# A hybrid decoder block on eight cores: last norms of the second sequence inside its attention loop, state space matrices loaded in pieces, scan products on GpSimd, first tile of x loaded alone

## The chip, the cores and the metric

The kernel runs on the eight cores of one Trainium2 chip. Each core computes two of the sixteen sequences by itself; nothing is exchanged between cores. The metric is the device time in microseconds (us) of the slowest core.

## What is computed

One decoder block on x of 16 sequences, 2048 tokens, width 1024:

```python
h = rmsnorm(x, norm_mix_g);  proj = h @ w_in            # q, k, v, u, two gates
outs, lses = for (window, dilation) in ((128, 1), (512, 4), (2048, 16)):
    dilated_group_attention(q, k, v, window, dilation)   # 4 heads of 64 each
attn = sum(softmax(lses) * outs)                          # merge of the three groups
ssm = glu(gelu(diagonal complex state space model of u))  # 32 groups, 64 states each
x = x + (sigmoid(gate0) * (attn @ w_attn_out) + sigmoid(gate1) * ssm) @ w_out
x = x + (silu(h2 @ w_gate) * (h2 @ w_up)) @ w_down        # h2 = rmsnorm(x), d_ff = 2816
out = rmsnorm(x, norm_final_g)
```

## The kernel before, in words

Every engine has its own hand-written list of instructions; semaphores tie them together. A core goes through five stages: attention and state space model of sequence 0 (functions ending in `_b`, with `_a` and `_c` parts woven in), its output projections (`_d`), the same two stages for sequence 1, and the feed-forward network of both (`_ffn`).

**Norm (`_a`).** A tile of 128 tokens of x is loaded into one of four buffers `xst` (`sp_a`), squared and turned into a root on ScalarE (`act_a`, L506 to L513), scaled on VectorE (`dve_a`, L520), transposed on TensorE (`pe_a`, L530) and copied into `h_fm` (`dve_a_evac`, L536). Tiles 0 to 15 are sequence 0, tiles 16 to 31 sequence 1. Tiles 16 to 31 are done during the output stage of sequence 0, at places given by the tables `HOOKS` and `LATER`; the last four (28 to 31) stand between the last output products of that stage (positions (4, 0) to (4, 3) and (5, 0)).

**Attention (`_b`).** A loop of 48 iterations `ix` per sequence: 16 blocks of each attention group. Per iteration TensorE computes the scores (L825 to L833), transposes q and k of the next block (L813), transposes the probabilities of the previous one (L844), projects q, k, v three blocks ahead (L795, L801) and multiplies the previous block's probabilities by v (L861, L862). VectorE takes maxima (L1021) and their negatives (L1027), and copies out of PSUM (L1006 and L1036 or L1038); ScalarE evacuates projections (L922 to L930) and exponentiates (L940); GpSimd applies the rotary embedding (`rope`, L1119 to L1123) and, from iteration 16 on, rescales what the previous group stored (`carry`, L1132, L1136). VectorE adds it (`fold`, L1045). Results of a block go out to `att` in memory from four buffers `ob` (SyncE, L1203), and come back as `st` for the next group, four iterations ahead (L1211). In iteration 0 to 15 of sequence 0 the tiles 4 to 15 of the norm are woven in.

**State space model (`_c`).** A second schedule is laid over the same loop, with times t = 2 ix and 2 ix + 1. `U_AT` places 16 projections to u (L610, weights `wus`), `UT_AT` their transposes (copied by L726), and `TG`, `TY`, `TT` place for each of 8 octets of channels: products with `matg` and tables (L642, L734 to L738), the scan (L711), two products of its result with tables `P1`, `P2` (L720), the output products with `maty` (L660 to L665, then gelu on ScalarE, L692), and transposes back (L742, L697). The octets start at iteration 33 in sequence 0 and 22 in sequence 1. Per octet SyncE loads `matg` and two `tab` (`sp_c_gs`, L758, L762) and `maty` (`sp_c_y`, L767), 384, 2 x 256 and 896 KB, into two sets of buffers. `sp_c_first` loads both sets at once:

```python
for o in range(2):
    sp_c_gs(e, q, o)
    sp_c_y(e, q, o)
```

It runs in sequence 0 at iteration 28 of SyncE's list, where it waits for the matrices that the kernel itself derives from the parameters in iterations 2 to 28 (woven in as well: `dve_q_step`, `pool_e_step`, `pe_mats_*`; written out by L457 to L475), and in sequence 1 ahead of the loop.

**Large weights** are loaded by GpSimd's queue, converted from float32 to bfloat16 on the way: `wg` of group 0 as its first instruction (L1628), of group 1 at iteration 1, of group 2 at iteration 14; `wus` at iteration 10 in sequence 0 (L1166) and, for sequence 1, ahead of the loop (L1639) behind the last norm; `dpw` (output stage, four pieces) at iterations 36 and 40 and behind the loop in sequence 0, and at 31, 33 and 38 (two pieces, L1247) in sequence 1.

TensorE starts sequence 1 behind a wait for all output products of sequence 0 (`d_x1` 32); its first projection is proj(0), then transp(0), which needs GpSimd's rope of block 0.

## Time and profile before

| what | value |
|---|---|
| runs shown | 2228.91, 2233.55, 2299.17 us; median 2233.55 us |
| profiled execution | 2229.84 us |
| its span, slowest core | 2228.3 us (cores 2214.2 to 2228.3 us) |
| TensorE busy | 2019.9 us, 91% |
| VectorE, ScalarE, GpSimd busy | 977.6, 904.9, 307.8 us |
| sequence 0, attention and state space | 0 to about 444 us |
| sequence 0, output stage | 444 to about 709 us |
| sequence 1, attention and state space | about 715 to 1042 us |
| sequence 1, output stage | 1042 to 1288 us |
| feed-forward | 1288 to 2228 us |

All times of rows are microseconds from the start of the span on the slowest core. The stages were told apart by the lines that TensorE works on. A shared line such as L795 stands for both sequences, so rows are told apart by their time.

### The profile page before, as it was taken

To read this page: it belongs to the slowest core of one execution; us is meant where nothing else is said; L and a number is where in the kernel's file an instruction comes from. 1 tells how busy PE (TensorE), PEld (TensorE's weight loads), DVE (VectorE), ACT (ScalarE), POOL (GpSimd) and SP (SyncE) were. 2 spreads that over 40 slices of the span, in tenths; PEclk is the share of its full clock that TensorE was granted. 3 is DMA by queue.
4 is the path that set the end of the run, shared out by engine and by line. 5 is a ranking of instruction groups with operands and counts; after the bars stand their busy time and mean duration, and the time that the engine had idled before them with its cause. 6 is when DMAs were issued, how large, how long until landed. Compare 5 with 4: busy or idle time off the path is not lost.

```text
span 2228.3 us, 37295 instructions; the slowest of 8 cores (2214.2 to 2228.3 us)
## 1 busy us (share of the span) xinstructions
PE 2019.9 (91%) x11819; PEld 1069.2 (48%) x12040; DVE 977.6 (44%) x1698; ACT 904.9 (41%) x1751; POOL 307.8 (14%) x612
## 2 busy tenths in 40 slices
PE   3778878799996999877999998999999999999998
PEld 2545556544443666654444444444444444444443
DVE  4875557645554447754445422222222223232312
ACT  4656637625443554665225213232323232332311
POOL 1555523200000223332000020000000000000000
PEclk9998889799998999998999999999999999999999
DMA  6435447472335123655422596202020202020201
GB/s 174 123 89 147 120 127 192 117 160 97 114 123 128 73 58 93 168 116 112 135 68 84 114 200 132 76 23 92 20 95 20 95 20 95 11 103 10 82 5 57
DMA packets 81132, 215.51 MB, mean 97 GB/s; under 512 B 15408, under 2 KB 37168, under 8 KB 76720
## 3 DMA queue, kind: packets, MB, share of 16 engines
q1 hardware_dynamic: 73600, 166.45, 22.7%
q0 software_dynamic: 7344, 46.66, 12.7%
q8 instruction: 105, 1.72, 0.3%
q14 instruction: 83, 0.68, 0.1%
HBM read 205.48 MB, written 57.39 MB: 118 GB/s over the span
## 4 chain that ended last, share of the span: by engine, by line
PE 74%; DVE 7%; issue 6%; DMA 5%; ACT 5%; POOL 1%; SPq 1%; DVEq 0%; another core or an unknown queue 0%; ACTq 0%; POOLq 0%
PE bank L1614 14%; PE bank L1593 14%; PE bank L1598 14%; PE bank L1293 5%; PE bank L1298 5%; PE bank L795 4%; PE bank L1342 3%; PE bank L1319 2%; PE bank L1314 2%; PE bank L610 2%; PE bank L801 2%; DMA st<-att 2%; PE bank L1309 1%; DVE zz L711 1%; DMA att<-ob 1%
## 5 line engine op out<-in xcount | busy, mean ns | idle before, releaser
L1593 PE MATMUL bank<-h2fm,wgu 128*128 128x512 bf16 x1382 | 329.9, 379 | 2.5 <-DVE xres L1400 1.2
L1598 PE MATMUL bank<-h2fm,wgu 128*128 128x512 bf16 x1378 | 329.9, 379 | 1.6
L1571 DVE TENSOR_TENSOR actb<-silu,bank 128x512 bf16<-128x512 f32 x176 | 121.1, 688 | 426.1 <-PE bank L1598 411.9
L1614 PE MATMUL bank<-wd,actb 128*128 128x512 bf16 x1376 | 306.2, 381 | 1.7
L1533 ACT ACTIVATE silu<-bank 128x512 f32<-128x512 f32 x176 | 105.1, 597 | 406.9 <-PE bank L1593 405.5
L1593 PEld LDWEIGHTS bank<-h2fm,wgu 128*128 128x128 bf16 x1408 | 137.7, 98 | 167.5 <-issue 1.6
L1598 PEld LDWEIGHTS bank<-h2fm,wgu 128*128 128x128 bf16 x1408 | 137.7, 98 | 166.2
L1614 PEld LDWEIGHTS bank<-wd,actb 128*128 128x128 bf16 x1408 | 137.1, 98 | 161.1 <-issue 2.8
L940 ACT ACTIVATE prob<-bank,ob 128x256 bf16<-128x256 f32 (+1 forms) x384 | 140.2, 426 | 165.4 <-DVE ob L1027 118.3
L795 PE MATMUL bank<-wg,h_fm 128*128 128x512 bf16 x724 | 178.4, 389 | 4.2 <-issue 2.0
L1021 DVE TENSOR_REDUCE mx<-bank 128x2 f32<-128x256 f32 (+1 forms) x192 | 109.2, 569 | 95.5 <-PE bank L833 64.4
L1458 ACT ACTIVATE junkf<-xr 128x1024 bf16<-128x1024 f32 x32 | 33.8, 1056 | 227.9 <-DVE xr L1551 227.9
L801 PE MATMUL bank<-wg,h_fm 128*128 128x256 bf16 x768 | 102.8, 278 | 23.9 <-DVE qkT L1006 23.7
L1293 PE MATMUL bank<-h_fm,dpw 128*128 128x512 bf16 x495 | 121.1, 384 | 2.6 <-ACT sA L1359 1.1
L1298 PE MATMUL bank<-h_fm,dpw 128*128 128x512 bf16 x509 | 120.8, 379 | 0.2
L795 PEld LDWEIGHTS bank<-wg,h_fm 128*128 128x128 bf16 x768 | 86.8, 121 | 62.9 <-issue 8.5
L801 PEld LDWEIGHTS bank<-wg,h_fm 128*128 128x128 bf16 x768 | 83.5, 120 | 50.8 <-issue 32.5
L1551 DVE TENSOR_TENSOR xr<-bank,xr 128x512 f32<-128x512 f32 x64 | 44.2, 690 | 138.9 <-PE bank L1614 138.9
L1342 PE MATMUL bank<-wos,mrg 128*128 128x512 bf16 x376 | 88.5, 393 | 10.7 <-DVE xres L1400 10.2
L1119 POOL TENSOR_TENSOR rp<-q,ropec 128x128 f32<-128x128 f32 x96 | 56.8, 592 | 273.6 <-ACT qktm L924 273.4
L1382 DVE TENSOR_TENSOR sE<-sE,bank 128x512 f32<-128x512 f32 x64 | 44.0, 687 | 93.8 <-ACT sE L1363 93.8
L1293 PEld LDWEIGHTS bank<-h_fm,dpw 128*128 128x128 bf16 x512 | 49.7, 99 | 61.4 <-issue 8.0
(192 smaller groups left out, 2874.4 us busy)
## 6 DMA issues: line engine op xcount, KB each, us to landing
xst<-x SPq DMA_DIRECT2D x32, 512.0 KB, 7.2
xres<-x SPq DMA_DIRECT2D x32, 512.0 KB, 5.3
x1buf<-xres SPq DMA_DIRECT2D x32, 512.0 KB, 3.5
xf<-x1buf SPq DMA_DIRECT2D x32, 512.0 KB, 4.6
xr<-x1buf SPq DMA_DIRECT2D x32, 512.0 KB, 3.6
out<-xr SPq DMA_DIRECT2D x32, 512.0 KB, 2.6
maty<-ssm_mats SPq DMA_DIRECT2D x16, 896.0 KB, 8.6
dpw<-wdp POOLq DMA_DIRECT2D x8, 1664.0 KB, 15.5
```

The costliest lines, as they stand in the source:

```text
L795: ins = e.matmul(bQK[:, :], lhsT=hblk[:, kc, :], rhs=W3[:, kc, 0:512], start=kc == 0, stop=kc == 7)
L801: ins = e.matmul(bV, lhsT=hblk[:, kc, :], rhs=W3[:, kc, 512:768], start=kc == 0, stop=kc == 7)
L940: ins = e.activation(out=prob[ix % 2][:, h * 256:(h + 1) * 256][:, cols], in_=bS2[par][:, (h // 2) * 256:(h // 2 + 1) * 256][:, cols], fun ...
L1021: e.tensor_reduce(out=top_, in_=bS2[par][:, :].rearrange("p (j k) -> p j k", j=2)[:, :, lo:256], axis=mybir.AxisListType.X, op=ALU.max).th ...
L1293: ins = e.matmul(bG0[:, :], lhsT=W[:, kc, cs], rhs=H3[:, kc, tsl], start=kc == 0, stop=kc == 7)
L1298: ins = e.matmul(bG1[:, :], lhsT=W[:, 8 + kc, cs], rhs=H3[:, kc, tsl], start=kc == 0, stop=kc == 7)
L1342: ins = e.matmul(bO[half][:, :], lhsT=MG3[:, kc, i * 128:(i + 1) * 128], rhs=WO3[:, kc, half * 512:(half + 1) * 512], start=kc == 0, stop= ...
L1533: e.activation(out=silu[m % 2][:], in_=banks[m % 2][:, :], func=AF.Silu).then_inc(sg["f_silu"], 1)
L1571: e.tensor_tensor(out=AC3[:, c, :], in0=silu[m % 2][:], in1=banks[2 + m % 2][:, :], op=ALU.mult).then_inc(sg["f_act"], 1)
L1593: ins = e.matmul(banks[m % 2][:, :], lhsT=W[:, kc, cs], rhs=H2[:, kc, :], start=kc == 0, stop=kc == 7)
L1598: ins = e.matmul(banks[2 + m % 2][:, :], lhsT=W[:, 8 + kc, cs], rhs=H2[:, kc, :], start=kc == 0, stop=kc == 7)
L1614: ins = e.matmul(bF[k % 3][:, :], lhsT=AC3[:, c, i * 128:(i + 1) * 128], rhs=WDF[c][:, half * 512:(half + 1) * 512], start=c == 0, stop=c ...
```

## The change

1. Tiles 28 to 31 of the norm leave the end of the output stage. ScalarE still squares 28 and 29 there, and VectorE scales 28. TensorE's transposes and VectorE's copies of all four, VectorE's scaling of 29 to 31 and ScalarE's part of 30 and 31 stand in iterations 0 to 3 of sequence 1. TensorE's wait for `d_x1` moves from ahead of the loop to its first product with v (pv of block 0), and GpSimd waits for `d_o` ahead of clearing `vaug`. The whole state space schedule of sequence 1 moves four iterations later (u from iterations 2 to 17 to 6 to 21, the octets from 22 to 26), the two last `dpw` pieces from iteration 38 to 42, and `wus` for sequence 1 to iteration 3.
2. `wus` has a buffer of its own per sequence; that of sequence 0 is loaded at iteration 5 instead of 10 and waits for nothing. `tang` and `tkk` lie in other places.
3. The first `matg`, `tab` and `maty` are loaded over iterations 28, 29, 30 and 32 of SyncE's list (6, 7, 8 and 10 in sequence 1).
4. The two products behind each scan move from VectorE to GpSimd (`pool_c`), and VectorE copies the transposed probabilities (`ptcopy`) ahead of the state space work of an iteration; ScalarE copies `yact_fm` ahead of `attn_fm`.
5. At the start `wg` of group 0 waits for the first tile of x; the first projections stand between the first norms.

```diff
@@ -171,2 +171,2 @@
-        tang = at("tang", 171, 2048, F32)
-        tkk = at("tkk", 179, 2048, F32)
+        tang = at("tang", 77, 2048, F32)
+        tkk = at("tkk", 130, 2048, F32)
@@ -175 +175 @@
-        wus = at("wus", 77, 8 * 512)
+        wus = [at(f"wus{q_}", kb, 8 * 512) for q_, kb in enumerate((171, 77))]
@@ -559,2 +559,2 @@
-        U_AT = [{2 * (12 + i): i for i in range(16)}, {2 * (2 + i): i for i in range(16)}]
-        UT_AT = [{58 + o: o for o in range(8)}, {36 + o: o for o in range(8)}]
+        U_AT = [{2 * (12 + i): i for i in range(16)}, {2 * (6 + i): i for i in range(16)}]
+        UT_AT = [{58 + o: o for o in range(8)}, {44 + o: o for o in range(8)}]
@@ -562 +562 @@
-        for q_, first in enumerate((33, 22)):
+        for q_, first in enumerate((33, 26)):
@@ -589 +589 @@
-        WU3 = wus[:].rearrange("p (k c) -> p k c", k=8)
+        WU3 = [w_[:].rearrange("p (k c) -> p k c", k=8) for w_ in wus]
@@ -610 +610 @@
-                    ins = e.matmul(u_bank(q, i)[:, :], lhsT=HS[:, kc, i, :], rhs=WU3[:, kc, :], start=kc == 0, stop=kc == 7)
+                    ins = e.matmul(u_bank(q, i)[:, :], lhsT=HS[:, kc, i, :], rhs=WU3[q][:, kc, :], start=kc == 0, stop=kc == 7)
@@ -714,7 +713,0 @@
-                e.wait_ge(sg["c_scan"], n + 1)
-                if o == 0:
-                    e.wait_ge(sg["c_x0"], 4 * (q + 1))
-                if n >= 2:
-                    e.wait_ge(sg["c_y"], 2 * (n - 1))
-                for k, P in enumerate((P1, P2)):
-                    e.tensor_tensor(out=v4(P[o % 2])[:, :, 1:128], in0=v4(zz)[:, :, 0:127], in1=v4(tab[o % 2][k])[:, :, 0:127], op=ALU.mult).then_inc(sg["c_p"], 1)
@@ -723,2 +715,0 @@
-                if q == 0 and o == 0:
-                    e.wait_ge(sg["s_tab_out"], 64)
@@ -745,0 +737,13 @@
+        def pool_c(e, q, t):
+            if t - 1 in GS_AT[q]:
+                o = GS_AT[q][t - 1]
+                n = q * 8 + o
+                e.wait_ge(sg["c_scan"], n + 1)
+                if o == 0:
+                    e.wait_ge(sg["c_x0"], 4 * (q + 1))
+                if n >= 2:
+                    e.wait_ge(sg["c_y"], 2 * (n - 1))
+                for k, P in enumerate((P1, P2)):
+                    e.tensor_tensor(out=v4(P[o % 2])[:, :, 1:128], in0=v4(zz)[:, :, 0:127], in1=v4(tab[o % 2][k])[:, :, 0:127], op=ALU.mult).then_inc(sg["c_p"], 1)
+
+
@@ -778,3 +782,3 @@
-            for o in range(2):
-                sp_c_gs(e, q, o)
-                sp_c_y(e, q, o)
+            sp_c_gs(e, q, 0)
+
+        C_FIRST = [{29: (sp_c_gs, 1), 30: (sp_c_y, 0), 32: (sp_c_y, 1)}, {7: (sp_c_gs, 1), 8: (sp_c_y, 0), 10: (sp_c_y, 1)}]
@@ -850,0 +855,2 @@
+                if q == 1 and ix == 0:
+                    e.wait_ge(sg["d_x1"], 32)
@@ -877,6 +883,4 @@
-                for t in range(4):
-                    pe_a(e, t)
-            e.wait_ge(sg["smask_in"], 16 * (q + 1))
-            for k_ in range(3):
-                proj(k_)
-                if k_ == 0:
+            for k_ in range(4):
+                if q == 0:
+                    pe_a(e, k_)
+                if k_ == 1:
@@ -883,0 +888,3 @@
+                if k_ < 3:
+                    proj(k_)
+            e.wait_ge(sg["smask_in"], 16 * (q + 1))
@@ -891,0 +899,2 @@
+                if q == 1 and ix < 4:
+                    pe_a(e, LATE + ix)
@@ -965,2 +974,2 @@
-                for t in range(4):
-                    act_a(e, t)
+                act_a(e, 0)
+                act_a(e, 1)
@@ -970 +979,3 @@
-                    act_a(e, k_ + 4)
+                    act_a(e, k_ + 2)
+            if q == 0:
+                act_a(e, 5)
@@ -976,0 +988,2 @@
+                if 2 * ix in YT_AT[q]:
+                    act_c(e, q, 2 * ix)
@@ -979 +992,2 @@
-                act_c(e, q, 2 * ix)
+                if 2 * ix not in YT_AT[q]:
+                    act_c(e, q, 2 * ix)
@@ -981,0 +996,2 @@
+                if q == 1 and ix < 2:
+                    act_a(e, LATE + 2 + ix)
@@ -983,2 +999,2 @@
-                    if ix + 7 < 16:
-                        act_a(e, ix + 7)
+                    if ix + 6 < 16:
+                        act_a(e, ix + 6)
@@ -1060,0 +1077,3 @@
+                for t in range(2):
+                    dve_a(e, t)
+                    dve_a_evac(e, t)
@@ -1062 +1081,3 @@
-                for t in range(4):
+            qkcopy(0)
+            if q == 0:
+                for t in range(2, 4):
@@ -1064,3 +1085 @@
-                    if 1 <= t:
-                        dve_a_evac(e, t - 1)
-                dve_a_evac(e, 3)
+                    dve_a_evac(e, t)
@@ -1068 +1086,0 @@
-            qkcopy(0)
@@ -1077 +1094,0 @@
-                dve_c(e, q, 2 * ix)
@@ -1079,0 +1097,5 @@
+                dve_c(e, q, 2 * ix)
+                if q == 1 and ix < 4:
+                    dve_a_evac(e, LATE + ix)
+                    if ix < 3:
+                        dve_a(e, LATE + ix + 1)
@@ -1145,0 +1168,2 @@
+            if q == 1:
+                e.wait_ge(sg["d_o"], 32)
@@ -1159,0 +1184,2 @@
+                pool_c(e, q, 2 * ix)
+                pool_c(e, q, 2 * ix + 1)
@@ -1164,3 +1190,7 @@
-                if q == 0 and ix == 10:
-                    e.wait_ge(sg["a_normed"], 16)
-                    e.dma_start(out=wus[:], in_=wu).then_inc(sg["wu_in"], 16)
+                if q == 0 and ix == 5:
+                    e.dma_start(out=wus[0][:], in_=wu).then_inc(sg["wu_in"], 16)
+                if q == 1 and ix == 3:
+                    for k in range(4):
+                        e.wait_ge(sg[f"d_x1{k}_out"], 16 * 4)
+                    e.wait_ge(sg["a_normed"], 32)
+                    e.dma_start(out=wus[1][:], in_=wu).then_inc(sg["wu_in"], 16)
@@ -1181 +1211 @@
-                if q == 1 and ix == 38:
+                if q == 1 and ix == 42:
@@ -1191,0 +1222 @@
+                sp_a(e, 5)
@@ -1193 +1224 @@
-                for t in range(5, 11):
+                for t in range(6, 11):
@@ -1195,2 +1225,0 @@
-            if q == 1:
-                sp_c_first(e, q)
@@ -1216,2 +1245,5 @@
-                    if ix == 28:
-                        sp_c_first(e, q)
+                if ix == (28, 6)[q]:
+                    sp_c_first(e, q)
+                if ix in C_FIRST[q]:
+                    load, o = C_FIRST[q][ix]
+                    load(e, q, o)
@@ -1231 +1263,2 @@
-        if_next = [(tb, dc) for tb in (1, 2, 3) for dc in (1, 3, 5, 7)] + [(4, i) for i in range(4)]
+        if_next = [(tb, dc) for tb in (1, 2, 3) for dc in (1, 3, 5, 7)] + [(4, 0)]
+        LATE = 28
@@ -1236 +1268,0 @@
-        LATER[0][(5, 0)] = 31
@@ -1268,2 +1300,2 @@
-                    if tb == 3 and (4, i) in HOOKS[q]:
-                        front(e, HOOKS[q][(4, i)])
+                    if q == 0 and tb == 3:
+                        front(e, LATE + i)
@@ -1347,2 +1378,0 @@
-            if (5, 0) in LATER[q]:
-                later(e, LATER[q][(5, 0)])
@@ -1368,3 +1398,3 @@
-            for i in range(4):
-                if (4, i) in HOOKS[q]:
-                    front(e, HOOKS[q][(4, i)])
+            if q == 0:
+                front(e, LATE)
+                front(e, LATE + 1)
@@ -1404,2 +1433,0 @@
-            if (5, 0) in LATER[q]:
-                dve_a_evac(e, LATER[q][(5, 0)])
@@ -1627,0 +1656 @@
+            e.wait_ge(sg["a_x0_in"], 16)
@@ -1635,5 +1663,0 @@
-            e.wait_ge(sg["d_x1"], 32)
-            for k in range(4):
-                e.wait_ge(sg[f"d_x1{k}_out"], 16 * 4)
-            e.wait_ge(sg["a_normed"], 32)
-            e.dma_start(out=wus[:], in_=wu).then_inc(sg["wu_in"], 16)
@@ -1646,2 +1669,0 @@
-                if q == 1:
-                    e.wait_ge(sg["d_x1"], 32)
```

What the change makes of the lists of instructions, at three places.

TensorE, from the end of the output stage of sequence 0 into the loop of sequence 1 (L530 transposes a norm tile, `wos` is the output product, `wg` the projections), before:

```order
L530 MATMUL bank<-identb,htm_51 128x128 x8
L1342 MATMUL bank<-wos,mrg 128x512 x16
L530 MATMUL bank<-identb,htm_50 128x128 x8
L1342 MATMUL bank<-wos,mrg 128x512 x16
L530 MATMUL bank<-identb,htm_51 128x128 x8
L1342 MATMUL bank<-wos,mrg 128x512 x16
L530 MATMUL bank<-identb,htm_50 128x128 x8
L530 MATMUL bank<-identb,htm_51 128x128 x8
L795 MATMUL bank<-wg_53,h_fm 128x512 x8
L801 MATMUL bank<-wg_53,h_fm 128x256 x8
L813 MATMUL bank<-identb,qktm_61 128x128 x4
```

After, the same place, and then the first rows of the loop behind it, from the scores of block 0 on:

```order
L1369 MATMUL bank<-wos,mrg 128x512 x2
L530 MATMUL bank<-identb,htm_51 128x128 x8
L1374 MATMUL bank<-wos,mrg 128x512 x48
L799 MATMUL bank<-wg_53,h_fm 128x512 x8
L805 MATMUL bank<-wg_53,h_fm 128x256 x8
L817 MATMUL bank<-identb,qktm_61 128x128 x4
```

```order
L829 MATMUL bank<-smask,identb 128x2x128
L837 MATMUL bank<-qkT_64 128x128 x2
L829 MATMUL bank<-smask,identb 128x2x128
L837 MATMUL bank<-qkT_64 128x128 x2
L817 MATMUL bank<-identb,qktm_62 128x128 x4
L530 MATMUL bank<-identb,htm_50 128x128 x8
L799 MATMUL bank<-wg_53,h_fm 128x512 x8
```

Four of the five groups of transposes have left the place between the output products, and the three output products of 16 matmuls now stand in a row (x48); the transposes come one in each of the first four iterations, behind the scores.

SyncE, iterations 28 and 29 of sequence 0 (`st` and `att` are the attention state, `matg`, `tab` and `maty` the matrices of the first two octets), before:

```order
L475 DMA ssm_mats<-kpad 16x4x256 x8
L758 DMA matg_151<-ssm_mats 128x1536
L762 DMA tab_144<-ssm_tab 128x512
L762 DMA tab_145<-ssm_tab 128x512
L767 DMA maty_153<-ssm_mats 128x3584
L758 DMA matg_152<-ssm_mats 128x1536
L762 DMA tab_146<-ssm_tab 128x512
L762 DMA tab_147<-ssm_tab 128x512
L767 DMA maty_154<-ssm_mats 128x3584
L1203 DMA att<-ob_72 128x264
L1211 DMA st_86<-att 128x264
L1203 DMA att<-ob_73 128x264
```

After:

```order
L475 DMA ssm_mats<-kpad 16x4x256 x8
L762 DMA matg_152<-ssm_mats 128x1536
L766 DMA tab_145<-ssm_tab 128x512
L766 DMA tab_146<-ssm_tab 128x512
L1232 DMA att<-ob_72 128x264
L1240 DMA st_86<-att 128x264
L762 DMA matg_153<-ssm_mats 128x1536
L766 DMA tab_147<-ssm_tab 128x512
L766 DMA tab_148<-ssm_tab 128x512
L1232 DMA att<-ob_73 128x264
L1240 DMA st_87<-att 128x264
L771 DMA maty_154<-ssm_mats 128x3584
```

The store of `ob` and the load of `st` of iteration 29 stood behind eight loads of matrices, and now stand behind three.

VectorE, one iteration of sequence 0 with a scan (`zz` is its result, `probT` the copy of the probabilities, `ob<-bank,opr` the fold that opens the next iteration), before:

```order
L1055 TENSOR_TENSOR attm_92<-ob_72,den 128x256
L1006 COPY qkT_64<-bank 128x512
L734 TENSOR_TENSOR m_148<-bank,tab_144 128x512
L736 TENSOR_TENSOR m_149<-bank,tab_145 128x512
L738 TENSOR_TENSOR m_148<-m_148,m_149 128x512
L1038 COPY probT_69<-bank 128x4x128
L711 SCALAR_TENSOR_TENSOR zz<-r,m_148 128x128 x4
L720 TENSOR_TENSOR P_140<-zz,tab_144 128x4x127
L720 TENSOR_TENSOR P_142<-zz,tab_145 128x4x127
L1045 TENSOR_TENSOR ob_73<-bank,opr_89 128x260
L1021 TENSOR_REDUCE mx_93<-bank 128x2
L1027 SCALAR_TENSOR_TENSOR ob_71<-mx_93,st_85 128x2
```

After:

```order
L1071 TENSOR_TENSOR attm_92<-ob_72,den 128x256
L1022 COPY qkT_64<-bank 128x512
L1054 COPY probT_69<-bank 128x4x128
L725 TENSOR_TENSOR m_149<-bank,tab_145 128x512
L727 TENSOR_TENSOR m_150<-bank,tab_146 128x512
L729 TENSOR_TENSOR m_149<-m_149,m_150 128x512
L711 SCALAR_TENSOR_TENSOR zz<-r,m_149 128x128 x4
L1061 TENSOR_TENSOR ob_73<-bank,opr_89 128x260
L1037 TENSOR_REDUCE mx_93<-bank 128x2
L1043 SCALAR_TENSOR_TENSOR ob_71<-mx_93,st_85 128x2
```

And GpSimd there, after (`rp` and `qktm` are the rope of a block, `dm` and `opr` the carry of the next):

```order
L1141 TENSOR_TENSOR rp_0_80<-q_76,ropec 128x128
L1142 TENSOR_TENSOR rp_1_81<-q_76,ropes 128x8x8
L1143 TENSOR_TENSOR rp_1_81<-q_76,ropes 128x8x8
L1145 TENSOR_TENSOR qktm_62<-rp_0_80,rp_1_81 128x8x16
L747 TENSOR_TENSOR P_142<-zz,tab_147 128x4x127
L747 TENSOR_TENSOR P_144<-zz,tab_148 128x4x127
L1154 TENSOR_TENSOR dm_96<-ob_74,st_88 128x4
L1158 TENSOR_TENSOR opr_90<-st_88,wst_98 128x260
```

The copy into `probT` has gone ahead of the products with the tables, the two `P` have left VectorE, and on GpSimd they stand between the rope of one iteration and the carry of the next.

## Rows read from the trace of the kernel before

**Rows 1.** Windows by stage: busy us (instructions) of each engine, clock, DMA.

```profile
core 4: us, PE busy (x) PEld busy (x) DVE busy (x) ACT busy (x) POOL busy (x), PEclk, DMA share, GB/s
...
303.20:336.40 33.20, 16.66 (x122) 11.74 (x120) 15.15 (x35) 7.13 (x20) 5.86 (x15) 0.74 0.51 154
...
699.00:727.50 28.50, 17.11 (x90) 9.29 (x92) 9.26 (x12) 7.71 (x20) 5.20 (x19) 0.76 0.68 184
727.50:861.90 134.40, 131.84 (x1135) 89.15 (x1154) 63.89 (x142) 74.51 (x194) 37.80 (x102) 1.00 0.19 55
861.90:987.80 125.90, 102.60 (x963) 77.41 (x976) 88.93 (x197) 75.11 (x165) 40.97 (x98) 0.93 0.54 147
987.80:1042.00 54.20, 40.12 (x322) 27.30 (x324) 29.61 (x96) 35.68 (x88) 21.20 (x54) 0.86 0.42 82
```

**Rows 2.** Timeline of TensorE, 688 to 719: start, duration, [idle before <- releaser].

```profile
688.23 3.61 PE L1342 MATMUL bank<-wos,mrg 128*128 128x512 bf16 x16
...
703.33 1.01 PE L530 MATMUL bank<-identb,htm 128*128 128x128 bf16 x8 [7.58 <-DVE h_fm L536]
...
714.53 1.01 PE L530 MATMUL bank<-identb,htm 128*128 128x128 bf16 x8 [5.26 <-DVE h_fm L536]
715.77 3.19 PE L795 MATMUL bank<-wg,h_fm 128*128 128x512 bf16 x7 [0.22 <-issue]
```

**Rows 3.** Timeline of ScalarE, 699 to 720.

```profile
699.24 1.06 ACT L506 ACTIVATE junk<-xst 128x1024 bf16<-128x1024 f32 x1 [11.99 <-DMA xst<-x]
...
701.55 1.06 ACT L506 ACTIVATE junk<-xst 128x1024 bf16<-128x1024 f32 x1 [0.42 <-DMA xst<-x]
...
719.05 0.28 ACT L922 ACTIVATE q<-bank 128x128 f32<-128x128 f32 x1 [6.72 <-PE bank L795]
```

**Rows 4.** Timeline of the start, 0 to 49, and the loads of wg from the page.

```profile
19.25 1.06 ACT L506 ACTIVATE junk<-xst 128x1024 bf16<-128x1024 f32 x1 [5.76 <-DMA xst<-x]
...
35.56 3.62 PE L795 MATMUL bank<-wg,h_fm 128*128 128x512 bf16 x8
...
48.75 0.27 PE L825 MATMUL bank<-smask,identb 128*128 128x256 bf16 x1
...
wg<-wqkv POOLq DMA_DIRECT2D x6, 1536.0 KB, 15.6
```

**Rows 5.** The chain that ended last (two DMAs), and TensorE's timeline at 139.

```profile
65.78 15.10 DMA att<-ob
...
129.40 9.73 DMA wus<-wu
...
139.52 3.60 PE L610 MATMUL bank<-wus,h_fm 128*128 128x512 bf16 x8 [5.81 <-DMA wus<-wu]
```

**Rows 6.** The chain that ended last, 303 to 321.

```profile
303.53 0.33 SPq L758
...
309.16 11.06 DMA st<-att
```

**Rows 7.** Timeline of VectorE, an iteration with a scan, 904 to 908.

```profile
904.61 1.36 DVE L711 TENSOR_TENSOR_SCAN zz<-r,m 128x128 f32<-128x128 f32 x4
906.14 1.40 DVE L720 TENSOR_TENSOR P<-zz,tab 128x508 bf16<-128x508 f32 x2 [0.17 <-DVE zz L711]
907.46 0.68 DVE L1036 COPY probT<-bank 128x1024 bf16<-128x1024 bf16 x1
```

**Rows 8.** By source line: engine, times of one in ns (min/median/max).

```profile
L403 POOL TENSOR_TENSOR te<-s_cs,PI x8: 2132/2138/3117, 73.8 to 251.3; 128x1088 f32<-128x1088 f32 x8
...
L1136 POOL TENSOR_TENSOR opr<-st,wst x64: 618/620/1138, 181.1 to 1034.0; 128x260 f32<-128x260 f32 x64
...
L1027 DVE SCALAR_TENSOR_TENSOR ob<-mx,st x128: 160/161/1396, 170.2 to 1032.8; 128x2 f32<-128x2 f32 x128
```

**Rows 9.** Late loads of sequence 1: GpSimd's issue, and the chain that ended last.

```profile
995.05 1.12 POOL L1247 DMA_DIRECT2D dpw<-wdp  x2
...
1002.03 16.30 DMA st<-att
```

2 lines of the change are left out of this document (1 added, 1 removed).

## The prediction

> **What bounds the kernel now.** I first read the page's busy shares: TensorE is at work 91% of the span, so time can only be won where it is not. The windows by stage say where that is [rows 1]. In 727.5 to 861.9 (sequence 1, projections to u in the loop) TensorE is busy 131.84 of 134.40 us, so nothing moved there can save time. Three places are different: the hand-over between the sequences (699 to 727.5: 17.11 of 28.50 us busy, clock 0.76), the first octets of sequence 0 (303.2 to 336.4: 16.66 of 33.20), and the iterations with a scan (861.9 to 987.8: 102.60 of 125.90, VectorE 88.93). I then read the timeline of each, and the chain of waits that ended last, for what TensorE waits on. The feed-forward (about 940 us) and the two output stages are close to full and are not changed, apart from the end of the first.
>
> **Part 1, the hand-over.** The product of 16 matmuls at 688.23 takes 3.61 us [rows 2]. Three of them remain, which makes 688.2 + 3 x 3.6 = 699.1. Before, TensorE waits 7.58 and 5.26 us between them for the norm of tiles 29 and 31, which wait for their loads (11.99 us for tile 29 on ScalarE, [rows 3]), and the first projection starts at 715.77. Now only tiles 27's transposes are left there, and it can start at 699.1. Is anything else late then? Its evacuation on ScalarE stands behind the square and root of tile 29, which starts at 699.24 when the load lands, and is over when tile 30 starts at 701.55; the projection itself is done at about 701.2. So the evacuation moves from 719.05 to about 701.3: 17.8 us. The four groups of transposes come back in iterations 0 to 3: 1.01 us at the low clock, so 0.5 at the full one, 4 x 0.5 = 2.0 us. VectorE's and ScalarE's share of them fits beside TensorE there (in that stage they are busy 63.89 and 74.51 of 134.4 us). Moving u and the octets four iterations later puts the same work over other iterations: the stage with u is TensorE's either way, and the plain iterations at the end only become plain ones near the start. I take that as nothing, bounds -3 and +5. **Part 1: -15.8 us**, bounds -18 and -9.
>
> **Part 2, the start.** The first square waits for tile 0 until 19.25, since the tile's load was issued just behind that of wg; the first projection stands behind four norms at 35.56, the first scores at 48.75 [rows 4]. Now tile 0 is alone, at about 6 us (estimate: its 512 KB at the 98 KB per us of wg, 1536 KB in 15.6 us). wg then lands at 6 + 15.6 = 21.6 at the earliest, and later by what SyncE has put in front of it by then (three tiles, gains and matrices). So the first projection lies between 22 and 35.6; I take the middle, 29. Of the 6.6 us, about 2 go again: tiles 2 and 3 are now normed between the projections and TensorE waits for them. **-4.5 us**, bounds -8 and +1.
>
> **Part 3, wus for sequence 0.** TensorE waits 5.81 us for it and then runs the first product at half speed (3.60 us; half of the 3.61 us for 16 at full clock is 1.8) [rows 5]. Both go: -7.6. The load is now issued at iteration 5, behind that of wg of group 1, whose landing already holds a store of ob for 15.10 us [rows 5]. wus takes 9.73 us more, and the next store could be late by up to that; but it is needed only four iterations later, so I take +1.1. **-6.5 us**, bounds -8 and +3.
>
> At this place a rule of the Trainium skill can be held against the rows. The store of 132 KB, issued behind a running load of GpSimd's queue, took 15.10 us, thus waited for the load. "DMA: Bandwidth & Descriptors", section "Queues, rings and completion order", has each DMA engine take turns between queues, packet by packet; by that the store would have been done early, and the +1.1 here and the +1 of part 6 would be nothing. The trace does not agree, so they stay.
>
> **Part 4, matrices in pieces.** SyncE's loads for both octets start at 303.53, and the load of st issued at 309.16 lands 11.06 us later, at 320.2 [rows 6]: 3.6 MB went in front of it, 16.7 us from the first issue. Now 0.9 MB stands in front, which is 4.2 us by that rate, and it lands at about 310.5. VectorE's maxima of block 33 wait for just that: -9.7. Next late is maty of octet 0, which comes behind matg of octet 1, at about 318, about when its products are due: +0.7. **-9 us**, bounds -10.5 and -2. In sequence 1 the first loads waited for nothing and save nothing.
>
> **Part 5, the products of the scan.** In an iteration with a scan VectorE has hardly a gap: the scan ends at 905.97, the two products last until 907.5, and only then comes probT, for which the product with v waits [rows 7]. Taking both away frees 1.55 us, 16 times 24.8 us. What does it cost on GpSimd? Its two-input operations take 2138 ns for 1088 elements and 620 ns for 260 [rows 8], so about 1.83 ns per element and 0.14 us, 1.07 us for 508: a pair 2.15 us, 0.6 longer than on VectorE, but beside VectorE's fold and maxima. What is queued behind it there is the carry of the next iteration, which needs VectorE's maxima first. The other cost is that the engines hold each other up: the small L1027 with two inputs takes 161 ns and up to 1396, and L403 on GpSimd 2138 and up to 3117 [rows 8]. Now L1027 comes twice just while the pair runs. If one in each iteration waits for most of one product I lose 0.85 us. 16 x (1.55 - 0.85) = **-11.2 us**. Bounds: 0 (all given back) and -25 (all kept; the stage could shrink to TensorE's 102.6 [rows 1], so the engine allows it). That probT and yact_fm are copied earlier is in this range.
>
> A rule of the Trainium skill speaks against this part. "SBUF — State Buffer", section "Who interferes with whom", calls the port pair of VectorE and GpSimd an exclusive lock: an instruction of VectorE with two SBUF inputs blocks, or is blocked by, a GpSimd instruction that reads SBUF, for its whole length. The maxima in rows 8 agree with it. By it both L1027 would wait in each of the 16 iterations, and the part would be near nothing; that is the first rival.
>
> **Part 6, the late dpw.** In sequence 1 two dpw loads are issued at 995.05, and a load of st issued at 1002.03 takes 16.30 us [rows 9]. Now they go out at iteration 42, some 2 to 4 us ahead of the load for block 47, which would land up to 18 us on; it is needed four iterations later (54.20 us for the last ten, [rows 1], so about 20). **+1 us**, bounds 0 and +7.
>
> **Sum.** -15.8 - 4.5 - 6.5 - 9.0 - 11.2 + 1.0 = -46.0 us. The profiled execution took 2229.84 us: 2183.8, I say 2184. That execution lies 3.7 us below the median of the runs shown, 2233.55, and I do not add that.
>
> **The rivals.**
> First: the lock gives back what part 5 moves. For: the maxima in rows 8. Against: the medians there are the undisturbed times. Part 5 is 0 and the time 2183.8 + 11.2 = 2195.
> Second: VectorE is the whole bound of those iterations, and the earlier probT helps too. For: it has no gap in rows 7. Against: ScalarE and TensorE have their own share. Part 5 is -25: 2170.
> Third: what is won at the hand-over and the start is lost further on. ScalarE has two more squares in iterations 0 and 1, wus of sequence 0 holds up a store for the whole 9.73 us, and the start gains nothing. Part 1 at -9, part 2 at 0, part 3 at +2: 2184 + 6.8 + 4.5 + 8.5 = 2204. For: each wait is on a path without slack. Against: TensorE has 17.11 of 28.50 us at the hand-over.
> Fourth, on the other side: GpSimd becomes the bound of the iterations with a scan. Each of the two products is held up by 0.98 us (3117 - 2138) and each of the two L1027 by 1.24 (1396 - 161) [rows 8], and the 0.6 us of the longer pair comes on top: 5.0 us per scan, 81 us, while parts 1 to 4 and 6 give 34.8. 2229.84 - 34.8 + 81 = 2276. It decides from 34.8 / 16 = 2.2 us per scan on. Against: those are the worst cases in 128 and 8.
> That the change doesn't do what it says I see only in part 4: had SyncE's wait for the derived matrices been the bound, st would stay at its time; but the row starts at 303.53 and the landing comes 16.7 us later.
>
> **How the numbers follow.** The forecast (2176 to 2191) 0.41, first rival 0.20, second 0.20, third 0.15, fourth 0.04. The range leaves out the fourth and the ends of the second and third: 2167 to 2208. A measurement of this kernel can tell about 2% from no change; 2% below the median of the runs shown is 2188.9. The second rival and two thirds of the forecast lie below it, and a little of the first: 0.2 + 0.29 + 0.05 = 0.54. Slower by over 2% would be over 2278: 0.02, the upper half of the fourth. The rest, 0.44, is within 2%.
>
> **What would show it.** Right: no TensorE wait over 3 us between the last output products of sequence 0 and the first projection; first projection near 29 us; no wait for wus; the maxima of block 33 some 10 us behind the first matg; scan iterations about 0.7 us shorter, L1027 with a higher mean than now. Wrong: long waits of the carry or of the output products for GpSimd's products, stores of ob that take over 10 us around iterations 5 to 9, or VectorE waiting for st at the last block.

## The result and the profile after

The kernel after takes 2215.33 us (median of 5 runs, 2213.94 to 2220.79) against 2233.55 us: ratio 0.9934, 95% interval 0.9911 to 0.9957. The profiled span went from 2228.3 to 2213.8 us (slowest core each time). So 18 us were won where 46 were forecast, and the time lies outside the range of 2167 to 2208. In some executions of either kernel the cores of one die run at a lower granted clock and take longer; all ratios here leave those executions out.

To find the rest, the starts of the 96 iterations (the first matmul with smask of each, L825 before, L829 after) were compared on the two profiled cores. Iterations are counted from 0. Where the trace has no record of that matmul, as in iteration 1 on the profiled core after, its start is taken from the rows beside it. The column of the mean over all eight cores does the same with every core, since a span differs by some 15 us from core to core.

| stretch, from and to the start of an iteration | after minus before, profiled core | mean of eight cores | forecast |
|---|---|---|---|
| start to iteration 1 of sequence 0 | -0.6 | +0.4 | -4.5 (part 2) |
| 1 to 13 (wus arrives) | -6.4 | -6.4 | -6.5 (part 3) |
| 13 to 33 | -3.0 | -1.5 | 0 |
| 33 to 36 (first octets) | -6.7 | -8.7 | -9 (part 4) |
| 36 to 47 (octets) | -1.7 | -1.4 | -5.6 (half of part 5) |
| 47 to iteration 0 of sequence 1 | -16.0 | -12.0 | -15.8 (part 1) |
| sequence 1, 0 to 47 | **+20.5** | **+13.9** | -4.6 (half of part 5, and part 6) |
| behind it | -0.6 | +0.5 | 0 |

Up to the first scores of sequence 1 the change had won 34.4 us; then 20.5 of them were given back. The windows say in which stage. They answer to [rows 1]: first octets, hand-over, stage with u, then the 16 iterations with octets (26 to 41, before 22 to 37).

```profile
core 0: us, PE busy (x) PEld busy (x) DVE busy (x) ACT busy (x) POOL busy (x), PEclk, DMA share, GB/s
293.20:326.60 33.40, 22.37 (x173) 16.17 (x172) 20.25 (x47) 11.73 (x29) 12.38 (x22) 0.80 0.81 231
664.70:693.10 28.40, 24.15 (x122) 12.00 (x123) 11.43 (x16) 9.20 (x22) 5.19 (x19) 0.94 0.69 190
693.10:823.20 130.10, 127.26 (x1076) 84.84 (x1095) 65.01 (x139) 74.26 (x195) 37.49 (x100) 1.00 0.31 78
...
848.90:992.50 143.60, 102.83 (x936) 77.14 (x949) 81.07 (x189) 80.06 (x171) 58.26 (x114) 0.88 0.48 126
```

The hand-over looks as forecast: TensorE is busy 24.15 of 28.40 us, where it was 17.11 of 28.50. The last line is the loss. TensorE does the same work there (102.83 us against 102.60) and VectorE less (81.07 against 88.93), and yet the stage takes 143.6 us instead of 125.9. So no engine is full; something is waited for. One iteration of it, iteration 34, takes 27.8 us by itself. It does so on cores 0 and 7; on the other six iteration 34 takes 11.9 to 17.6 us and iteration 35 another 11.9 to 14.0. Before, iteration 35 takes 13.1 to 18.7 us on the eight cores and 34 only 6.5 to 9.7. So a smaller stall was there before, and the profiled core shows the new one at its worst: over all cores the stage grew by 12.7 us in the mean (126.2 to 138.9), not by 17.7. The timeline of SyncE's queue shows what it issued there:

```profile
891.12 0.38 SPq L762 DMA_DIRECT2D matg<-ssm_mats  x1
900.22 0.80 SPq L766 DMA_DIRECT2D tab<-ssm_tab  x2
901.11 0.38 SPq L1232 DMA_DIRECT2D att<-ob  x1
901.80 1.35 SPq L1240 DMA_DIRECT2D st<-att  x1
```

SyncE stood for almost 9 us at the wait for c_p ahead of the tables. That is the semaphore of GpSimd's products; GpSimd's timeline at the same time:

```profile
896.06 0.45 POOL L1141 TENSOR_TENSOR rp<-q,ropec 128x128 f32<-128x128 f32 x1 [2.44 <-ACT qktm L933]
...
897.64 2.51 POOL L747 TENSOR_TENSOR P<-zz,tab 128x508 bf16<-128x508 f32 x2
900.09 0.59 POOL L1279 DMA_DIRECT2D dpw<-wdp  x1
```

And VectorE's, with the scan and with the maxima that wait for st:

```profile
892.72 1.81 DVE L711 TENSOR_TENSOR_SCAN zz<-r,m 128x128 f32<-128x128 f32 x4
...
929.00 0.42 DVE L1037 TENSOR_REDUCE mx<-bank 128x2 f32<-128x256 f32 x1 [20.77 <-DMA st<-att]
```

Read together: the scan was over at 894.5. GpSimd could have begun the products then, but rope stands ahead of them in its order, and waited 2.44 us for ScalarE's copy. The products were done at 900.15, and in the same moment two things were let go: GpSimd's own next instruction, the load of dpw(0) at 900.09 (1664 KB), and SyncE, whose store of ob and load of st followed at 901.11 and 901.80. The small transfers came just behind the large one. The chain that ended last has the load of st with 27 us:

```profile
901.80 27.04 DMA st<-att
...
1002.98 15.88 DMA st<-att
```

Before, SyncE issued the same store 0.4 us ahead of dpw(0) (938.29 and 938.64), and VectorE waited 7.31 us for st, not 20.77. The second row answers to [rows 9] and part 6: 15.88 us against 16.30, and nothing waits for it, iteration 46 takes 4.47 us.

Two smaller things stand out. In iteration 40 TensorE waits for the products; its timeline, with the same matmul of iteration 39 as the first row:

```profile
969.80 0.27 PE L660 MATMUL bank<-maty,U 128*128 128x256 bf16 x1
...
979.48 0.37 PE L664 MATMUL bank<-maty,P 128*128 128x256 bf16 x1 [3.34 <-POOL P L747]
...
979.86 0.42 PE L660 MATMUL bank<-maty,U 128*128 128x256 bf16 x1
```

The scan had ended at 972.83, the products began at 976.87, behind a rope that waited 3.60 us for ScalarE; that iteration takes 12.6 us and its neighbours 6.4 to 7.1. The wait is 3.3 us, but TensorE also comes back at the lower of its clock levels, 1.2 GHz (granted clock 0.50 from 979.5 to 981, 1.00 from 968 to 970.8; 0.42 us for a matmul of 256 columns that took 0.27 before it), and ScalarE's copies for the next blocks are late by as much.

The start shows why part 2 won nothing. TensorE's timeline, 25 to 48:

```profile
25.36 3.44 PE L799 MATMUL bank<-wg,h_fm 128*128 128x512 bf16 x8 [1.95 <-DMA wg<-wqkv]
...
36.51 1.03 PE L805 MATMUL bank<-wg,h_fm 128*128 128x256 bf16 x8 [2.21 <-DVE qkT L1022]
...
42.78 0.27 PE L829 MATMUL bank<-smask,identb 128*128 128x256 bf16 x1
...
46.51 1.01 PE L530 MATMUL bank<-identb,htm 128*128 128x128 bf16 x8 [2.49 <-DVE htm L520]
47.31 3.62 PE L799 MATMUL bank<-wg,h_fm 128*128 128x512 bf16 x8
```

And VectorE's, 30 to 36:

```profile
30.23 0.69 DVE L536 COPY h_fm<-bank 128x1024 bf16<-128x1024 bf16 x1 [4.83 <-PE bank L530]
30.83 0.68 DVE L333 TENSOR_TENSOR t<-s_bs,fre 128x512 f32<-128x512 f32 x1
...
35.95 0.42 DVE L1022 COPY qkT<-bank 128x512 bf16<-128x512 bf16 x1 [0.17 <-DVE BYs L339]
```

The first projection came 10.2 us earlier [rows 4], more than forecast. Then VectorE idled 4.83 us for tile 1, did 5 us of set-up, and only then the copy of qkT for which the second projection waited. The first scores still came 6.0 us earlier; iteration 0 gave 5.4 of them back, since tile 4 is normed later in ScalarE's order and TensorE, idle before it, ran the next projection at the lower clock (granted clock 0.50 from 47 to 52).

### The profile page after: what moved, and what is told of

Its sections match the earlier page's. It is cut to its first block, busy times and chain, and to the rows that moved or that the text cites. A ratio compares the mean times of both kernels' runs of the same rounds, so it can differ in the third digit from the quotient of the medians.

```text
span 2213.8 us, 37292 instructions; the slowest of 8 cores (2198.3 to 2213.8 us)
## 1 busy us (share of the span) xinstructions
PE 2013.8 (91%) x11817; PEld 1069.1 (48%) x12040; DVE 968.2 (44%) x1666; ACT 906.7 (41%) x1751; POOL 348.1 (16%) x644
## 3 DMA queue, kind: packets, MB, share of 16 engines
q0 software_dynamic: 7344, 46.66, 12.6%
## 4 chain that ended last, share of the span: by engine, by line
PE 74%; DMA 6%; issue 6%; ACT 6%; DVE 4%; POOL 2%; SPq 2%; DVEq 0%; another core or an unknown queue 0%; ACTq 0%; POOLq 0%
PE bank L1642 14%; PE bank L1621 14%; PE bank L1626 14%; PE bank L1325 5%; PE bank L1330 5%; PE bank L799 4%; PE bank L1374 3%; PE bank L1346 2%; PE bank L1351 2%; DMA st<-att 2%; PE bank L805 2%; PE bank L610 2%; PE bank L1341 1%; PE bank L848 1%; DMA xst<-x 1%
## 5 line engine op out<-in xcount | busy, mean ns | idle before, releaser
L949 ACT ACTIVATE prob<-bank,ob 128x256 bf16<-128x256 f32 (+1 forms) x384 | 140.0, 428 | 135.5 <-DVE ob L1043 88.7
L1037 DVE TENSOR_REDUCE mx<-bank 128x2 f32<-128x256 f32 (+1 forms) x192 | 109.2, 569 | 89.8 <-PE bank L837 59.6
```

Source lines behind the costliest of these rows:

```text
L949: ins = e.activation(out=prob[ix % 2][:, h * 256:(h + 1) * 256][:, cols], in_=bS2[par][:, (h // 2) * 256:(h // 2 + 1) * 256][:, cols], fun ...
L1037: e.tensor_reduce(out=top_, in_=bS2[par][:, :].rearrange("p (j k) -> p j k", j=2)[:, :, lo:256], axis=mybir.AxisListType.X, op=ALU.max).th ...
```

## The experiments

All are against the kernel before on the same chip, as ratios; times of the kernel after were not taken again beside them. "Octets" is the length of the 16 iterations of sequence 1 that carry octet work, on the profiled core; the mean over the eight cores stands in the table behind the experiments.

**e1: dpw(0) early.**

```diff
-                if ix == 36 - 5 * q:
+                if ix == (36, 18)[q]:
```

> The kernel after, with one edit: GpSimd issues dpw(0) of the second sequence in iteration 18 instead of 31 (its place in SBUF is free all through that sequence). Theory (the load of dpw(0) at 900.09 got in front of the store of ob and the load of st at 901.1 and 901.8, and cost the 20.77 us wait of VectorE at L1037): iteration 34 of the second sequence falls from 27.8 us to under 14, nothing stalls in iterations 18 to 22 (the loads of st are issued four iterations ahead there), and the kernel takes 2196 to 2206 us against 2215. Rival (the stall comes from the second load, dpw(1), and from SyncE's held queue, not from dpw(0)): iteration 34 or the one after still stalls by over 15 us, and the time stays at 2211 to 2217. Second rival (the load stalls iterations 18 to 22 instead): those take over 10 us more in all, the time stays too.

Measured: 2205.64 us, ratio 0.9875 (0.9856 to 0.9893). Iteration 34 takes 9.4 us, iterations 18 to 22 are as long as in the kernel after to 0.1 us, octets 126.1 us. The theory holds: one load's place cost 10 us by the medians (13 by the ratios).

**e2: products back on VectorE.** The copy of probT stays ahead.

```diff
                 ins.then_inc(sg["c_scan"], 1)
+                e.wait_ge(sg["c_scan"], n + 1)
...
+                for k, P in enumerate((P1, P2)):
+                    e.tensor_tensor(out=v4(P[o % 2])[:, :, 1:128], in0=v4(zz)[:, :, 0:127], in1=v4(tab[o % 2][k])[:, :, 0:127], op=ALU.mult).then_inc(sg["c_p"], 1)
...
-                pool_c(e, q, 2 * ix)
-                pool_c(e, q, 2 * ix + 1)
```

> The kernel after, with the two products of each scan back on VectorE right behind the scan (part 5 without its copy of probT). Theory (part 5 is worth little: on GpSimd the products wait behind rope and take 2.5 us, hold SyncE's wait for them and TensorE's outputs y, and so made the stall of iteration 34): SyncE issues the tables of octet 3 about 4 us earlier, the store of ob and the load of st go ahead of dpw(0), iteration 34 of the second sequence falls from 27.8 us to under 20, iteration 40 from 12.6 to under 8; against that VectorE has 16 x 2.6 us more, of which some 10 to 15 us reach the end; in all 2207 to 2216. Rival (part 5 gains what was predicted, 11 us, and the stall has nothing to do with it): iteration 34 stays at 27 us, and the time is 2224 to 2230.

Measured: 2203.01 us, ratio 0.9867 (0.9842 to 0.9891), lower than the theory had it; octets 129.6 us. **Part 5, forecast at -11.2 us, costs 12 us in the place where it stands** (by the medians; 15 by the ratios). SyncE's queue in this run:

```profile
890.81 0.37 SPq L756 DMA_DIRECT2D matg<-ssm_mats  x1
895.75 0.79 SPq L760 DMA_DIRECT2D tab<-ssm_tab  x2
896.64 0.38 SPq L1224 DMA_DIRECT2D att<-ob  x1
897.33 0.32 SPq L1232 DMA_DIRECT2D st<-att  x1
```

And GpSimd's issue of dpw(0) in it:

```profile
897.34 0.59 POOL L1271 DMA_DIRECT2D dpw<-wdp  x1
```

The tables follow matg after 4.9 us, not 9.1, and the store of ob goes out 0.7 us ahead of dpw(0). Iteration 34 then takes 7.7 us instead of 27.8, and the next one 18.8, by the following pair of transfers (VectorE waits 12.12 us for st): a part of the stall stays whoever makes the products. Iterations 38, 40 and 41 take 6.4, 6.9 and 6.9 us.

**e3: dpw(0) and dpw(1) four iterations later.**

```diff
-                if ix == 36 - 5 * q:
+                if ix == 36 - q:
...
-                if ix == 40 - 7 * q:
+                if ix == 40 - 3 * q:
```

> The kernel after, with dpw(0) and dpw(1) of the second sequence in iterations 35 and 37 instead of 31 and 33, that is as far behind the octets as in the kernel before, whose octets begin four iterations earlier. Theory (moving the octets without the loads made the collision): the stall falls back to what it is before, some 8 us, and lies in iteration 38 or 39; the octets' 16 iterations take 126 to 132 us instead of 143.6; 2202 to 2208 us. Rival (the stall belongs to the loads wherever they stand): 20 us or more again, later, and 2212 to 2218.

Measured: 2205.81 us, ratio 0.9878 (0.9857 to 0.9899), octets 126.6 us, both within the theory. The stall of some 8 us that the theory had kept is not there: iteration 34 takes 7.8 us and VectorE has no wait for st left in that stage; iteration 40 is still long, 14.7 us.

**e4: the kernel before, dpw(0) early** (the edit of e1).

> The kernel before, with dpw(0) of the second sequence in iteration 18 instead of 31. Theory (the kernel before pays the same collision at a smaller price, the 7.31 us wait of VectorE at 967.8 and SyncE's four loads of st at 956.15): iteration 35 falls from 15.9 us to 8 to 11, and 2225 to 2229 us against 2233.5, so that of the difference between the kernels some 8 us more belong to the collision. Rival (before, the wait comes from dpw(1) at 953.55): no change, 2232 to 2235.

Measured: 2229.26 us, ratio 0.9985 (0.9973 to 0.9996), octets 118.3 us against 125.9, iteration 35 8.5 us against 15.9. The kernel before paid 7.6 us in this stage too; only 4 of them show in the time. Here the early load is not free: iterations 21 and 22 take 8.7 and 9.4 us instead of 5.4 and 6.6, and VectorE waits 3.5 us for st there.

**e6: both edits, e1 and e2.**

> The kernel after, with both edits of e1 and e2: dpw(0) of the second sequence in iteration 18, and the products back on VectorE. Theory (two faults that partly share a cost: the load of dpw(0) in front of small transfers, and the products' late place on GpSimd, which holds SyncE and TensorE): the stall of 18.8 us that e2 still has in iteration 35 falls to 8 or 9, the iterations 38 to 41 stay as short as in e2 (6.4, 6.7, 6.9, 6.9), and the time is 2191 to 2197 us. Rival (both edits only remove the same stall): 2201 to 2206, no better than either.

Measured: 2196.17 us, ratio 0.9850 (0.9801 to 0.9900). Octets 118.0 us: the theory, though the interval is wide. This is also the test of what the prediction took as nothing, the octets' move by four iterations: with products and load alike, 118.0 us here stand against 118.3 in e4 (117.6 and 119.5 in the mean of eight cores). The two kernels differ in more than the move, in the earlier copy of probT among others, but nothing of a price can be seen: **the move itself is free.**

**e7: dpw(0) early, products of even octets ahead of rope.**

```diff
+                pool_c(e, q, 2 * ix)
                 if ix + 3 < NBLK:
                     rope(ix + 3)
...
-                pool_c(e, q, 2 * ix)
                 pool_c(e, q, 2 * ix + 1)
```

> The kernel after, with dpw(0) early as in e1, and on GpSimd the products of an even octet ahead of rope in their iteration instead of behind it. Theory (what costs on GpSimd is the place behind rope, whose input comes from ScalarE late in the iteration: in iteration 40 of the second sequence the scan ended at 972.83 and the products began at 976.87): TensorE's wait at L664 goes from 4.9 us to under 2, iterations 38 and 40 from 9.8 and 12.3 us to 7 or 8, and the time is 2196 to 2203 us against 2205.6 in e1. Rival (it is GpSimd's 2.5 us for a pair, against 1.3 on VectorE, and the lock between them, whatever the place): 2203 to 2208.

Measured: 2191.73 us, ratio 0.9810 (0.9793 to 0.9826), better than the theory had it. Octets 116.5 us. Iteration 40 takes 6.8 us instead of 12.3, iteration 38 8.1 instead of 9.8, TensorE's waits at L664 in the stage are 1.6 us instead of 4.9. GpSimd's timeline in iteration 40:

```profile
950.15 2.48 POOL L747 TENSOR_TENSOR P<-zz,tab 128x508 bf16<-128x508 f32 x2 [1.61 <-DVE zz L711]
952.59 0.45 POOL L1141 TENSOR_TENSOR rp<-q,ropec 128x128 f32<-128x128 f32 x1
```

Now it waits for the scan and rope runs behind, with no wait of its own: ScalarE's copy is there by then. The pair still takes 2.48 us, so what was lost in e1 was the place and not the length. The rival falls as an account of that loss. Of the gain over e1, 6.8 us lie in the octets of sequence 1 and 6.5 in iterations 33 to 47 of sequence 0, where the products moved as well (mean of eight cores, 109.8 us against 116.3).

But set it against e6, which has the products on VectorE and the load in the same early place. The whole of iterations 0 to 47 of sequence 1 takes 295.6 us here and 295.5 there (mean of eight cores), the octets 118.0 and 117.6, and the intervals of the ratios overlap. So ahead of rope the products cost nothing on GpSimd, and they gain nothing either: **the 11.2 us of part 5 are not found in any place.**

**e8: the set-up on VectorE ahead of tile 1's eviction.**

```diff
-                for t in range(2):
-                    dve_a(e, t)
-                    dve_a_evac(e, t)
+                dve_a(e, 0)
+                dve_a_evac(e, 0)
+                dve_a(e, 1)
                 dve_setup_b(e)
+                dve_a_evac(e, 1)
```

> The kernel after, with one edit at the start: VectorE does the set-up of the scan tables (30.83 to 35.77) before the eviction of tile 1, in its idle 4.83 us ahead of 30.23, instead of behind it. Theory (the 9.9 us that the first projection came earlier were lost because VectorE copied q and k of block 0 only at 35.95, which held TensorE's second projection for 2.21 us and all that follows): the first scores come at 38 to 40 instead of 42.7, and the time falls by 2 to 5 us to 2210 to 2213. Rival (iteration 0 waits for tile 4, which comes from ScalarE's order): the scores come earlier, iteration 0 takes 13 us, and the time stays at 2214 to 2217.

Measured: 2217.10 us, ratio 0.9921 (0.9899 to 0.9943): by the time no difference that can be told from the kernel after. By the profile the first scores come at 38.8 instead of 42.7, iteration 0 takes 9.7 us in both, and the 3.9 us are still there at iteration 34 of sequence 0; the mean span of eight cores is 2203.6 against 2207.0. The order of VectorE cost the start what the theory says, but that it shortens the kernel is not shown.

**e9: matrices of sequence 0 together again.**

```diff
                 if ix == (28, 6)[q]:
                     sp_c_first(e, q)
+                    if q == 0:
+                        sp_c_y(e, q, 0)
+                        sp_c_gs(e, q, 1)
+                        sp_c_y(e, q, 1)
-                if ix in C_FIRST[q]:
+                if q == 1 and ix in C_FIRST[q]:
```

> The kernel after, with the four first loads of the state space matrices of the first sequence together in iteration 28 again (part 4 undone there, the second sequence as it is). Theory (the pieces gain less than the wait that they remove, since iteration 35 gives 5 of 11.7 us back): iteration 33 goes to 21 to 23 us, 35 to about 7, and the time rises by 5 to 8 us to 2220 to 2224. Rival (the prediction's 9 us): 2224 to 2227. Second rival (the pieces gain nothing that lasts): 2214 to 2217.

Measured: 2224.65 us, ratio 0.9958 (0.9942 to 0.9974). The medians differ by 9.3 us; the ratios by 0.0024, or 5.4 us, with intervals that overlap a little. Iterations 33 to 35 take 22.8, 7.6 and 9.2 us, 39.6 together against 33.4 (37.3 against 29.6 in the mean of eight cores): part 4 is worth 5 to 9 us. That does not tell the theory from the first rival; the second is out.

**e10: products ahead of rope alone**, dpw(0) where it is after (the edit of e7 without that of e1).

> The kernel after, with the products of an even octet ahead of rope on GpSimd, and dpw(0) where it is after (iteration 31). Theory (the place behind rope makes both losses, SyncE's late release that set off the stall and TensorE's waits in iterations 38 and 40): the tables of octet 3 are issued 3 us earlier, the store of ob and the load of st go ahead of dpw(0), iteration 34 of the second sequence falls from 27.8 us to under 12 and what is left of the stall, some 18 us, moves to iteration 35 as in e2; 38 and 40 take 7 to 8 us; 2199 to 2206 us. Rival (the place only costs the two waits of TensorE): iteration 34 stays over 22 us, 2206 to 2211.

Measured: 2213.82 us, ratio 0.9906 (0.9878 to 0.9934). The profile agrees with the theory in part. On the profiled core iteration 34 takes 13.0 us (the theory had under 12), 35 15.0, 40 6.9, octets 135.5; in the mean of eight cores the octets take 131.5 us against 138.9. The store of ob goes out at 895.31, 0.6 us ahead of dpw(0) at 895.90, the load of st at 896.00 just behind it. The time, 2206.57 to 2233.18 us over ten runs, is too uncertain to tell theory and rival apart.

**e11: the kernel before with part 5 alone.** The products' lines leave dve_c for pool_c, as in the change.

```diff
                     for o, k in E_AT[ix]:
                         pool_e_step(e, o, k)
+                pool_c(e, q, 2 * ix)
+                pool_c(e, q, 2 * ix + 1)
...
-                dve_c(e, q, 2 * ix)
                 if ix >= 1:
                     ptcopy(ix - 1)
+                dve_c(e, q, 2 * ix)
```

> The kernel before, with part 5 alone: products on GpSimd behind rope, and the copy of probT ahead of VectorE's octet work. The prediction gave it 11.2 us. Theory (in this place it is worth next to nothing, as in e2 against after): 2230 to 2238 us against 2233.4, with waits of TensorE at the product matmul (L664 after) of several us in all. Rival (the prediction's term, lost only because of the collision of the kernel after): 2221 to 2226.

Measured: 2240.90 us, ratio 1.0019 (1.0003 to 1.0034). Not 11 us faster, but slightly slower, at the upper end of the theory by the ratio and above it in us. The octets take 137.5 us against 125.9 (134.2 against 126.2 in the mean of eight cores); iteration 34 takes 27.0 instead of 8.3, and iteration 35, where the smaller stall was, 8.4 instead of 15.9. SyncE's queue in it:

```profile
928.25 0.37 SPq L764 DMA_DIRECT2D matg<-ssm_mats  x1
937.27 0.79 SPq L768 DMA_DIRECT2D tab<-ssm_tab  x2
938.16 0.38 SPq L1211 DMA_DIRECT2D att<-ob  x1
938.85 1.89 SPq L1219 DMA_DIRECT2D st<-att  x1
```

GpSimd's timeline:

```profile
934.69 2.52 POOL L749 TENSOR_TENSOR P<-zz,tab 128x508 bf16<-128x508 f32 x2
937.14 0.59 POOL L1255 DMA_DIRECT2D dpw<-wdp  x1
```

And VectorE's waits, 858 to 1000 (us in total, times, longest):

```profile
DVE mx L1027 <- DMA st<-att: 20.0, 1, 20.0
```

It is the picture of the kernel after, with the octets where they were before. So the stall comes with part 5 and not with the move; my first thought, which e3 seemed to bear out (it only moves the load away), was that the move had made it.

**e12: ptcopy behind the octet work again.**

```diff
+                dve_c(e, q, 2 * ix)
                 if ix >= 1:
                     ptcopy(ix - 1)
-                dve_c(e, q, 2 * ix)
```

> The kernel after, with VectorE's copy of probT behind its octet work again. Theory (the copy's earlier place is the half of part 5 that is worth something): 2217 to 2223 us against 2215. Rival (it is worth nothing): 2213 to 2217.

Measured: 2219.89 us, ratio 0.9922 (0.9893 to 0.9950), octets 140.3 against 143.6. The interval covers that of the kernel after; no worth of that half can be seen.

**e13: e7, the start of e8, and ScalarE's tiles 3 and 4 ahead of blocks 1 and 2.** Beside the edits of e1, e7 and e8:

```diff
                 if q == 0:
-                    act_a(e, k_ + 2)
-            if q == 0:
-                act_a(e, 5)
+                    for t_ in ((2, 3), (4,), (5,))[k_]:
+                        act_a(e, t_)
```

> The kernel of e7 (dpw(0) early, products ahead of rope), with the start of e8 and, on ScalarE, the squares of tiles 3 and 4 ahead of the evictions of blocks 1 and 2. Theory (each of the three faults costs by itself, and they add up): the first scores come at 38 to 39 us, iteration 0 takes 6 to 8 us, and the time is 2184 to 2190 us against 2191.7, some 3.5 us below e7 by e8's mean span (2203.6 against 2207.0) and 1 to 2 more by ScalarE's order. Rival (what the start gains is lost until the loads of wu): 2190 to 2193.

Measured: 2188.1 and 2190.1 us, ratio 0.9790 (0.9758 to 0.9822). The first scores come at 40.2 us and iteration 0 takes 5.5, so iteration 1 starts at 45.8 instead of 52.4. Whether that adds anything to e7 is open: the interval covers e7's, and the mean span of eight cores is 2183.6 us against 2180.6. Both beat the kernel after.

The octets of sequence 1 in one table (us, on the profiled core, and in brackets the mean of the eight cores):

| products | dpw(0) in iteration 31 | in iteration 18 |
|---|---|---|
| VectorE, octets from 22 (before) | 125.9 (126.2) | 118.3 (119.5), e4 |
| VectorE, octets from 26 | 129.6 (128.4), e2 | 118.0 (117.6), e6 |
| GpSimd behind rope, from 22 | 137.5 (134.2), e11 | |
| GpSimd behind rope, from 26 | 143.6 (138.9), after | 126.1 (124.8), e1 |
| GpSimd ahead of rope, from 26 | 135.5 (131.5), e10 | 116.5 (118.0), e7 |

## Why the prediction was wrong

**Part 5 is the step that failed.** It had -11.2 us, with 0 as its worst end; e2 puts it at +12 us in the kernel after (2215.33 - 2203.01; the four iterations 38 to 41 and the stall of 34), e11 at +3 to +4 us in the kernel before. With the load out of the way it still costs 8.1 us in sequence 1 (126.1 - 118.0; 7.2 in the mean of eight cores). The sentence that missed is "What is queued behind it there is the carry of the next iteration". It asked what stands behind the products and not what stands ahead of them: rope, which waits for ScalarE 2.4 to 3.6 us. And it named GpSimd's queue alone, not SyncE's wait for c_p ahead of the tables, behind which stand the store of ob and the load of st. Output products that wait for GpSimd's products stood among its signs of being wrong, and they do (3.34 us in iteration 40), but had no price in the sum. The bound of 0 was a bound on VectorE's time, where the price was paid by TensorE, SyncE and the DMA. The size of the products was off as well (2.5 us a pair, 2.15 forecast), but e7 shows that this does not matter.

**The first rival did not make the loss, but its lock is real**, and it took back a good part of VectorE's gain. L1043 (L1027 before) hides it in the row that answers to [rows 8] (times of one in ns, least, median, most):

```profile
L1043 DVE SCALAR_TENSOR_TENSOR ob<-mx,st x128: 160/161/1393, 163.2 to 1020.2; 128x2 f32<-128x2 f32 x128
```

Median and maximum are those of before, 161 and 1396 ns, since only 10 of the 128 run beside a product in the kernel after, and four of them are longer (526 to 1206 ns); the slowest of all end, as before, with an L399 of GpSimd. In e7, where the products come at the maxima, 22 do, and their median is 785 ns, against 161 for the others. One place of e7, first GpSimd's products, then VectorE's instructions at the same time:

```profile
930.37 2.49 POOL L747 TENSOR_TENSOR P<-zz,tab 128x508 bf16<-128x508 f32 x2
```

```profile
930.34 0.41 DVE L1037 TENSOR_REDUCE mx<-bank 128x2 f32<-128x256 f32 x1
930.85 0.80 DVE L1043 SCALAR_TENSOR_TENSOR ob<-mx,st 128x2 f32<-128x2 f32 x1
931.57 0.41 DVE L1037 TENSOR_REDUCE mx<-bank 128x2 f32<-128x256 f32 x1
932.09 0.79 DVE L1043 SCALAR_TENSOR_TENSOR ob<-mx,st 128x2 f32<-128x2 f32 x1
```

Each L1043 ends when one of the two products ends; L1037, which reads one operand and that from PSUM, keeps its 0.41 us. In the kernel after it is L1071 (two inputs in SBUF) that is caught most: 1131 to 1217 ns in the five cases beside a product, 426 in the others, and the product behind it takes 1439 to 1465 ns instead of 1268. Over all 16 scans VectorE's instructions beside products are longer by 8.4 us in the kernel after and by 14.4 in e7, which is 0.5 and 0.9 us per scan; the forecast had 0.85. The busy times say the same: in the octets of sequence 1 VectorE makes 16 products less in e7 than in e2, worth 16 x 0.686 = 11.0 us, and is busy 85.36 us instead of 88.63, only 3.3 less. The Trainium skill ("SBUF — State Buffer", "Who interferes with whom") has such pairs block each other for a whole instruction, and the trace agrees. So the size of the lock in the sum was about right. What the forecast had left of the gain, 0.7 us per scan, did not reach the end, since the stages of e7 take as long as those of e6. That is what the first rival had, part 5 at 0, once the products stand in a good place; behind rope it is the order that costs.

The second rival (VectorE the bound, -25) fell: VectorE had 7.9 us less to do in the stage and the stage grew. The fourth had the right sign and named the wrong wait: GpSimd was busy 58.26 of 143.60 us, so it was not its load but its order.

**Part 1 was right**: -16.0 us on the profiled cores, -12.0 in the mean of eight, against -15.8. TensorE's waits of 7.58 and 5.26 us [rows 2] are replaced by one of 2.05. The part of it taken as nothing, the octets' move, was nothing (e6 against e4).

**Part 2 was a term of the wrong size**: the projection came earlier than taken (25.4 instead of 29), but the price of tiles normed between projections was 2 us in the sum and all of it in the run. It left out that VectorE's set-up now stood ahead of the copy of block 0. **Part 3** (-6.4 of -6.5) and **part 4** (-6.7 to -8.7 of -9) came close to what was forecast. In part 4 the landing "at about 310.5" does not follow from its terms: 303.53 and 4.2 us give 307.7. In part 4 iteration 33 gave 10.5 us, and 35 took 5 back when matg of octet 2 came late: TensorE waits 4.19 us for it. **Part 6** is nothing within what can be seen; iteration 47's load took 15.9 us and was hidden.

**One reading beside part 3 was wrong**, though it changed no term: that turns between the queues would have let the store through early, and that the trace speaks against them. The packets of both queues in the stretch where that store was held, before, 74 to 78 us (packets, MB, share of the 16 DMA engines; q0 is GpSimd's queue, q1 SyncE's), and in the stall after, 908 to 912:

```profile
q0 software_dynamic: 54, 0.66, 95.8%
q1 hardware_dynamic: 53, 0.06, 5.0%
```

```profile
q0 software_dynamic: 55, 0.73, 98.1%
q1 hardware_dynamic: 52, 0.11, 7.8%
```

Both queues move the same number of packets, but those of GpSimd's queue are of 12 or 13 KB and take 1.1 us each, those of SyncE's 1 or 2 KB and 0.1 us or less. That is what turns packet by packet give, and it is why the small transfers are slow: each of their packets stands behind a large one.

From 13 to 33, 1.5 to 3 us were won that no part had; where they come from was not followed up.

The sum again with what was measured on the profiled cores: -16.0 - 0.6 - 6.4 - 6.7 - 1.7 - 3.0 - 0.6 = -35.0, and +20.5 for sequence 1, gives -14.5 us, the difference of the spans. Without the failed step it would have been a kernel of about 2203 us (e2), and with the products in a better place and the load early 2192 us (e7), where the stages take as long as with the products on VectorE (e6). That e2 is 19 us above 2184 is close to what is left without part 5 (11.2), with part 2 at nothing (some 4), and with the 3.7 by which the profiled execution of before lay below the median.

## What to carry to other kernels

When work moves to another engine, read what stands *ahead* of its new place and what that waits for, and then everything that waits for its result, the queues that only issue transfers among them; busy time moved off a full engine is worth nothing if the result comes later. Between VectorE and GpSimd, busy time taken off the one can come back as longer instructions beside the other: 7.7 of 11.0 us here. A large load should not be issued in the same moment in which small, needed transfers are let go: here its place alone was worth 10 us, and its buffer had been free for the whole stage. When two changes meet, time the suspected one alone on the old kernel (e11): it named the cause that the timeline of the new kernel had left with two candidates.

## What the runs showed of the hardware

- A load of 1664 KB on GpSimd's queue, issued 1.7 us ahead of a load of 132 KB on SyncE's, made that one take 27.04 us on the profiled core; with the store 0.7 us and st 0.01 us ahead of the large load (e2), or the large load 13 iterations earlier (e1), the 27.8 us of iteration 34 became 7.7 and 9.4. From 908 to 912 the two queues moved 55 and 52 packets, of 13 and 2 KB. The Trainium skill ("DMA: Bandwidth & Descriptors", "Queues, rings and completion order") has each DMA engine take turns between queues, packet by packet, and the trace agrees; a transfer of many small packets is the one that pays.
- A product of 128x508 with two operands in f32 takes 1268 ns on GpSimd and 686 ns on VectorE (e2), 1.85 times as long. Beside it VectorE's instructions with two inputs in SBUF wait until it ends: L1043 785 ns in the median instead of 161 (e7), L1071 1131 to 1217 instead of 426 (after). L1037 and the copies, with one input, keep their times.
- A wait of TensorE of 3.34 us was followed by a stretch at the lower clock level, 1.2 GHz (granted clock 0.50 from 979.5 to 981, 1.00 from 968 to 970.8; 0.42 instead of 0.27 us for the same matmul). The iteration lost 5.5 us in all (12.3 in e1, 6.8 in e7), more than the wait; 2.0 of these are missing again in iteration 41 (6.4 in e1, 8.4 in e7).
